# Weight block sums made by accumulating GpSimd transfers instead of VectorE additions

## What was changed

The four sums of each block are no longer VectorE instructions. SyncE loads the first term of S1, S2 and S4 straight from the weights in HBM into the operand's place (three more transfers of 256 KB a block, behind the pair's own two); S3 is summed in place in `raw`. GpSimd then issues four transfers of 256 KB a block that add the second term onto the first. ScalarE waits for these transfers' semaphores instead of VectorE's. S4 gets a second place, the loads of these phases are unrolled, and the load of the positions moves to a later point of GpSimd's program.

```diff
-        block_sums = {S1: (19, 16), S2: (14, 17), S4: (15, 15)}
+        block_sums = {S1: (19, 16), S2: (14, 17), S4: (15, 18)}
...
+        def first_term(name, i, m):
+            rows, cols = {S1: (0, 1), S2: (0, 0), S4: (1, 0)}[m]
...
+            v = W[r0:r0 + nk * P, i * 256 + cols * P:i * 256 + (cols + 1) * P].rearrange("(k p) n -> p k n", p=P)
+            return v[:, rows:nk:2, :]
...
                     for (ks, cs), src in source(name, i):
                         sp.dma_start(raw[:, q, ks, cs], src).then_inc(s_load[q], 16)
+                    if name in BLOCKED:
+                        for m in (S1, S2, S4):
+                            sp.dma_start(operand(n, m, KTS[name]), first_term(name, i, m)).then_inc(s_term[m][q], 16)
...
                 elif m in (S1, S2, S3, S4):
-                    act.wait_ge(sum_v.sem, sum_v.at(name, i, m))
+                    act.wait_ge(s_sum[m][n % 2], BLOCK_USE[name, i])
...
-            def operand_sum(name, i, m):
...
-                dve.tensor_tensor(operand(n, m, nk), a, b, ALU.add).then_inc(sum_v.sem, sum_v.mark(name, i, m))
...
+            def block_sums_of(name):
+                for i in range(4):
+                    n, nk, q, use = P0[name] + i, KTS[name], (P0[name] + i) % 2, BLOCK_USE[name, i]
+                    pool.wait_ge(s_load[q], LANDED[n])
+                    pool.wait_ge(s_term[S1][q], use)
+                    pool.dma_start(operand(n, S1, nk), quarter(n, 1, 1, nk), accum_op=ALU.add).then_inc(s_sum[S1][q], 16)
+                    pool.dma_start(operand(n, S3, nk), quarter(n, 0, 0, nk), accum_op=ALU.add).then_inc(s_sum[S3][q], 16)
+                    pool.wait_ge(s_term[S2][q], use)
+                    pool.wait_ge(s_sum[S1][q], use)
+                    pool.dma_start(operand(n, S2, nk), operand(n, S1, nk), accum_op=ALU.add).then_inc(s_sum[S2][q], 16)
+                    pool.wait_ge(s_term[S4][q], use)
+                    pool.wait_ge(s_sum[S2][q], use)
+                    pool.dma_start(operand(n, S4, nk), operand(n, S2, nk), accum_op=ALU.add).then_inc(s_sum[S4][q], 16)
```

More of the change, by code:

```diff
@@ L162 @@
 BEFORE_BLOCKED = {PHASES[_i][0]: PHASES[_i + 1][0] for _i in range(len(PHASES) - 1) if PHASES[_i + 1][0] in BLOCKED}
+BLOCK_USE = {}
+_used = [0, 0]
+for _name in (x for x, _, _ in PHASES if x in BLOCKED):
+    for _i in range(4):
+        _s = (P0[_name] + _i) % 2
+        _used[_s] += 16
+        BLOCK_USE[_name, _i] = _used[_s]
 A11, S1, S2, A12, S3, S4, A22 = range(7)
@@ L266, in build_program @@
         block_p = signal("s_block_product")
-        sum_v, op_a, op_v = signal("s_weight_block_sum"), signal("s_weight_block_hi"), signal("s_weight_block_lo")
+        op_a, op_v = signal("s_weight_block_hi"), signal("s_weight_block_lo")
+        s_term = {m: [sem(f"s_block_term{m}_in{q}") for q in range(2)] for m in (S1, S2, S4)}
+        s_sum = {m: [sem(f"s_block_sum{m}_made{q}") for q in range(2)] for m in (S1, S2, S3, S4)}
         seed_a, gone_v = signal("s_bank_seeded"), signal("s_block_evacuated")
@@ L405, in source @@
             return columns(A[W][l], i * 256 + c0)
+        def first_term(name, i, m):
+            rows, cols = {S1: (0, 1), S2: (0, 0), S4: (1, 0)}[m]
+            l, nk = int(name[-1] if name[0] == "d" else name[3]), KTS[name]
+            if name[0] == "d":
+                W, r0 = A["w_mlp_down"][0], l * D
+            else:
+                W, r0 = A["ffn" + name[1] + "_w_down_2"][l], sum(FFN_PARTS[:int(name[4])]) * P
+            v = W[r0:r0 + nk * P, i * 256 + cols * P:i * 256 + (cols + 1) * P].rearrange("(k p) n -> p k n", p=P)
+            return v[:, rows:nk:2, :]
         def v_out(t):
@@ L569, in load @@
                             load_params(sp, b)
-                loop_pairs(sp, name, load, unroll=P0[name] < 2)
+                loop_pairs(sp, name, load, unroll=P0[name] < 2 or name in BLOCKED)
             for t in range(NB):
@@ L2435, in evacuate @@
                     return dve.scalar_tensor_tensor(dst, bank[:, 0:HALF], sign * scale, dst, ALU.mult, ALU.add)
-                def next_sum(name, i, m):
-                    if i < 3:
-                        operand_sum(name, i + 1, m)
                 def next_lo(name, i, x):
@@ L2463, in blocks @@
                         operand_lo(name, i, A12)
-                        operand_sum(name, i, S4)
                     operand_lo(name, i, S3)
@@ L2470, in blocks @@
                     operand_lo(name, i, S4)
-                    if i:
-                        next_sum(name, i, S1)
                     evacuate(i, extra, 1, 1, -1.0, None).then_inc(gone_v.sem, gone_v.mark(name, i, "q22"))
                     operand_lo(name, i, A22)
-                    if i:
-                        next_sum(name, i, S3)
-                    else:
+                    if i == 0:
                         mix_lo(name, KTS[name] // 2 - 1, D14, last_mix(name))
@@ L2480, in blocks @@
                     next_lo(name, i, 0)
-                    if i == 0 and name[0] == "d":
-                        next_sum(name, i, S3)
-                    next_sum(name, i, S2)
                     dve.wait_ge(seed_a.sem, seed_a.at(name, i, "w"))
@@ L2493, in first_operands @@
             def first_operands(name, at_):
-                if at_ == -1:
-                    for m in (S1, S3, S2, S4):
-                        operand_sum(name, 0, m)
                 if at_ == 0:
@@ L2501, in first_operands @@
                     operand_lo(name, 0, S1)
-                    operand_sum(name, 1, S1)
-                    operand_sum(name, 1, S3)
                 if at_ == 2:
@@ L2609, in body @@
                                 operand_lo(down, 0, S1)
-                                operand_sum(down, 0, S2)
                             dve.wait_ge(square_a.sem, square_a.at(name, i, 0))
@@ L2614, in body @@
                             mix_lo(down, i, D12, mlp_mix(i))
-                            if last:
-                                operand_sum(down, 0, S4)
-                                operand_sum(down, 1, S1)
                         elif last:
@@ L2641, in body @@
                             mix_lo(down, i, kind_, mlp_mix(i))
-                        if i == NPAIR[name] - 2:
-                            operand_sum(down, 0, S1)
-                            operand_sum(down, 0, S3)
                 def squares(ins):
@@ L2712, in body @@
                             mix_lo(down, i // 2, kind_, ffn_mix(q))
-                    if down and i == NPAIR[name] - 2:
-                        first_operands(down, -1)
                     if name == "f1u00":
@@ L3315, in _ @@
             pool.dma_start(mem_in[:, :, :], A["mem_2"][0].rearrange("(t p) d -> p t d", p=P)).then_inc(s_mem, 16)
-            pool.dma_start(ang[4].bitcast(I32), A["positions_2"].to_broadcast([P, S])).then_inc(s_pos, 16)
-            for l in range(2):
+            def block_sums_of(name):
[11 more added lines that the diff above has]
+                    pool.dma_start(operand(n, S4, nk), operand(n, S2, nk), accum_op=ALU.add).then_inc(s_sum[S4][q], 16)
+            for p in range(3):
+                block_sums_of(f"down{p}")
+            for l in range(2):
+                block_sums_of(f"f1d{l}0")
+                block_sums_of(f"f1d{l}1")
+                if l == 0:
+                    pool.wait_ge(s_wlo, 2 * P0["f1u02"])
+                    pool.dma_start(ang[4].bitcast(I32), A["positions_2"].to_broadcast([P, S])).then_inc(s_pos, 16)
                 for (kind_, t, k), a in adds.items():
@@ L3332, in _ @@
                                 .then_inc(conv_p.sem, conv_p.mark("short", l, x))
+                block_sums_of(f"f2d{l}0")
+                block_sums_of(f"f2d{l}1")
 def constants():
```

## The computation

```
up = relu(hn @ w_mlp_up[l]);   h = h + (up * up) @ w_mlp_down[l]
x  = x + 0.5 * (silu(h @ w_gate) * (h @ w_up)) @ w_down      # four times, width 2816
```

## Baseline

| what | value |
|---|---|
| median of 3 runs | 3327.89 us (3325.21 to 3329.2) |
| span of the profiled execution | 3326.2 us |
| busy PE / PEld / DVE / ACT / POOL | 99% / 84% / 68% / 46% / 8% |
| DMA, mean | 94 GB/s, 314.16 MB; SyncE's queue 30.4%, GpSimd's 0.9% of 16 engines' span |
| chain that ended last | PE 88%, of it 63% at L790 and 13% at L839 |
| sums on VectorE, L2383 | 176, median 684 to 685 ns each |
| A12 conversions of two blocks in a row | begin at 1938.12 and 1948.10 us |

### Profiler output for the unedited kernel

The page is one execution under the profiler, slowest core; times in us unless marked ns, Lnnn a source line. Parts: engine busy times, 40 slices in busy tenths (PEclk is TensorE's granted clock), DMA queues, the critical chain, the costliest instruction groups (busy, mean ns, idle before and its releaser), DMA issues.

```text
span 3326.2 us, 46590 instructions
## 1 busy us (share of the span) xinstructions
PE 3285.6 (99%) x17274; PEld 2782.0 (84%) x17274; DVE 2270.7 (68%) x3605; ACT 1536.5 (46%) x2466; POOL 252.9 (8%) x302
## 2 busy tenths in 40 slices
PE   8999999999999999999999999999999999999999
PEld 6878888888998889878888898889887788888897
DVE  5777877567777767678754677467656976457574
ACT  4455434345544444445744444344434565444343
POOL 1000000000000000038200000000000760000000
PEclk9999999999999999999999999999999999999999
DMA  4333333233333333322222333333333222223332
GB/s 147 89 89 89 108 99 92 92 105 102 102 102 92 99 102 102 92 85 81 90 89 64 94 99 99 92 107 101 93 98 96 84 95 77 76 77 98 105 101 77
DMA packets 424784, 314.16 MB, mean 94 GB/s; under 512 B 15433, under 2 KB 421377, under 8 KB 424593
## 3 DMA queue, kind: packets, MB, share of 16 engines
q1 hardware_dynamic: 421264, 301.77, 30.4%
q0 software_dynamic: 2896, 8.49, 0.9%
q10 hardware_dynamic: 432, 1.38, 0.1%
HBM read 309.46 MB, written 2.13 MB: 94 GB/s over the span
## 4 chain that ended last, share of the span: by engine, by line
PE 88%; DVE 4%; issue 3%; POOL 3%; ACT 1%; DMA 0%; SPq 0%; DVEq 0%; POOLq 0%; ACTq 0%
PE G L790 63%; PE B L839 7%; PE G L839 6%; POOL arena L3326 2%; PE G L1051 2%; PE G L1004 1%; PE B L779 1%; PE G L731 1%; PE B L708 1%; PE B L680 1%; PE B L1051 1%; DVE w_lo L2352 1%; PE G L1070 1%; PE B L645 1%; PE G L779 0%
## 5 line engine op out<-in xcount | busy, mean ns | idle before, releaser
L1471 ACT ACTIVATE w_hi<-raw 128x1024 fp32r<-128x1024 f32 x421 | 445.7, 1059 | 868.3 <-PE G L790 792.3
L2352 DVE TENSOR_TENSOR w_lo<-raw,w_hi 128x1024 fp32r<-128x1024 f32 x422 | 522.8, 1239 | 443.2 <-ACT w_hi L1471 434.1
L790 PE MATMUL G<-y_hi,w_hi 128*128 128x512 f32 x1824 | 720.6, 395 | 1.5 <-DVE w_lo L2352 1.4
L790 PE MATMUL G<-y_hi,w_lo 128*128 128x512 f32 x1824 | 710.4, 389 | 0.0
L790 PE MATMUL G<-y_lo,w_hi 128*128 128x512 f32 x1824 | 710.1, 389 | 0.0
L790 PE MATMUL G<-xn_hi,w_hi 128*128 128x512 f32 x1504 | 591.9, 394 | 3.5 <-DVE w_lo L2352 3.5
L790 PE MATMUL G<-xn_hi,w_lo 128*128 128x512 f32 x1504 | 585.7, 389 | 0.0
L790 PE MATMUL G<-xn_lo,w_hi 128*128 128x512 f32 x1504 | 585.4, 389 | 0.0
L790 PEld LDWEIGHTS G<-y_hi,w_hi 128*128 128x128 f32 x1824 | 342.5, 188 | 81.8 <-issue 10.3
L790 PEld LDWEIGHTS G<-y_lo,w_hi 128*128 128x128 f32 x1824 | 342.5, 188 | 73.8 <-issue 4.3
L790 PEld LDWEIGHTS G<-y_hi,w_lo 128*128 128x128 f32 x1824 | 342.4, 188 | 71.9
(11 more groups left out here) (560 smaller groups left out, 5857.4 us busy)
## 6 DMA issues: line engine op xcount, KB each, us to landing
raw<-in_w_in SPq DMA_DIRECT2D x128, 512.0 KB, 4.5
raw<-in_ffn_w_gate SPq DMA_DIRECT2D x88, 512.0 KB, 4.0
raw<-in_ffn_w_up SPq DMA_DIRECT2D x88, 512.0 KB, 5.2
raw<-in_ffn_w_down SPq DMA_DIRECT2D x64, 512.0 KB, 4.0
raw<-in_w_mlp_up SPq DMA_DIRECT2D x32, 512.0 KB, 4.6
raw<-in_w_mlp_down SPq DMA_DIRECT2D x32, 512.0 KB, 4.0
raw<-in_xa_wkv SPq DMA_DIRECT2D x32, 512.0 KB, 4.3
raw<-in_w_out SPq DMA_DIRECT2D x24, 512.0 KB, 4.1
```

What stands on the lines that cost most here:

```text
L790: m = pe.matmul(bank[:, 0:n], a[:, k, kt, :], b[:, kt * S:kt * S + n], start=(kt == tiles[0] and t == 0), stop=(kt == tiles[-1] and t == 2))
L1471: act.activation(weights_part(w_hi, n + 1, k), raw_part(n + 1, k), ACT.Copy).then_inc(s_whi, 1)
L2352: dve.tensor_tensor(weights_part(w_lo, n + 1, k), raw_part(n + 1, k), weights_part(w_hi, n + 1, k).bitcast(F32), ALU.subtract).then_inc(s_ ...
```

## A guess before measuring

TensorE was taken to bound the kernel. Late operands, 4 to 5 us for the third block and 2 to 3 for the fourth, about 7 us a phase, 75 over eleven, gave 3400 us from about 3327, between 3340 and 3480.

## Timing with the edit

Run time went up by 4.5%.

The kernel takes 3475.25 us (median of 4 runs, 3472.33 to 3478.75) against 3326.55 us before, measured beside it: a ratio of 1.0449, 95% interval 1.0434 to 1.0463, slower by 148.7 us. The profiled execution's span is 3476.8 us, its mean granted TensorE clock 0.983 (0.997 before).

The account below looks back on a forecast made before the run.

Parts of the forecast that it names:

- What bounds the kernel: TensorE bounds these phases too, its block-product waits only 1.4 us; taking 120 us of additions off VectorE frees almost nothing.
- That the operands come late: In each phase, third block's S1 at 11, S2 at 16, S4 at 20 to 21 us after load: 4 to 5 late.
- the deadlines: Third block's S1, S2 and S4 needed some 11, 12 and 16.3 us after its load can start, 2.5 us leeway included.
- the first two blocks of a phase: First two blocks of each phase have a pair of the phase before as slack; no loss was counted for them.
- the price of a transfer beside others: In a block, load with first terms takes 6.2 us, an accumulating GpSimd transfer of 256 KB 4.5 to 5 us.
- The serial chain: Before three operands: load, S1, S2, S4, each waiting for the one before; about 7 us a phase, 75 us over eleven.
- The named way to the other side: Accumulating transfer lands in under 3 us, chain meets each deadline, time stays about 3327 us; within 0.2% was given 12%.

## Afterwards

### Why the prediction had the side right and the size wrong

**The main cause.** The change slows the kernel by 148.7 us (3326.55 to 3475.25) because it gives the 16 DMA engines, by the queues' shares, about 14 us of transfers in every block of 10 us of products; the weight sums come late, and TensorE waits. The run that shows it left the first-term loads out and let the four transfers of a block copy instead of accumulate, with their order and their waits kept: it took 3336.71 us, so 138.5 us went with the engines' work. What else the change altered, the unrolled loads, S4's second place and the moved load of the positions, stayed in that run and can account for 10 us at most. The share of the DMA engines in one phase was 0.29 before, 0.95 with the change, and 0.55 there. Either reduction alone gave about half: 3407.97 us without the first terms, 3402.36 us with copies. So the comparison of 14 us with 10 is no sharp line: with copies a block had about 9.4 us of transfers, and the kernel was still 74 us slower than before.

**What bounds the kernel: right.** TensorE's waits at these products were 1.4 us before, so nothing was to be won by taking 120 us of additions from VectorE. VectorE's busy time fell by 105 us, and no run was faster than before, not even the one with hardly any late operand.

**That the operands come late: right, and the deadlines roughly so.** The prediction let an operand be about 2.5 us late for ScalarE before TensorE stops (its own terms, three products of 1.43 us less 1.4 us for the conversions, give 2.9). In the run without first terms and with copies one conversion waited 2.90 us and TensorE was busy for the whole of that phase.

**The step that failed: the first two blocks of a phase, put at nothing.** The prediction added up about 7 us a phase, 4 to 5 for the third block and 2 to 3 for the fourth; the first two were to have a pair of the phase before as slack. From before to after, the distance from one block's first conversion to the next grew by 0.6 us after the first block, 4.5 after the second, 5.0 after the third and 3.1 after the fourth, in the mean of the eleven phases. The last two come to 8.1 us where the prediction had 7. The first two come to 5.1 us, 56 us over the eleven phases, and that is most of the 75 us by which 3400 us was short. In the one phase whose rows were read, the second block's S4, the last sum of its chain, was issued 3.1 us after the third block's load and landed 7.6 us later. In ten of the eleven phases this transfer took about 6 to 8 us until ScalarE could convert it; in the other one the second block's S2, issued just behind the load, took 7.5 us.

**What was wrong beneath it: the price of a transfer beside others.** The prediction took 4.5 to 5 us for an accumulating transfer and 6.2 us for the load with its first terms, each as if it had the engines for itself, and never added up what all of them ask in a block. (It also called the first terms half as much more again; three transfers of 256 KB behind a pair of 1 MB are three quarters as much.) Measured in that phase: an S4 with no other transfer beside it took 3.26 us, one beside the next pair's load 7.6 us, an S2 behind S3 and beside a load 7.56 us; the first terms that S1 needs came 7.9 us after the load's issue. The Trainium skill, in "DMA: Bandwidth & Descriptors", section "Issuing engines are not separate DMA queues", says that transfers begun by SyncE, ScalarE or GpSimd run on the same 16 DMA engines and interleave; the traces agree, 3.26 us against 7.6 for a transfer of the same kind and size. That the third block's loss came out as forecast is partly luck: its S2 and S4 came 20.8 and 24.8 us after the load's issue, 4 to 5 us later than the 16 and 20 to 21 of the prediction, but the second block had by then lost 4.1 us in this phase (8.9 to 13.0) and so moved the moment at which they were wanted.

**Accumulating costs more than copying.** The same 256 KB took 1.96 us of all engines in the mean when accumulated and 0.80 us when copied, worked out from the share of GpSimd's queue. The Trainium skill, in "Collectives: The Full Stack", section "The bandwidth ceiling: the fold count and why AG ≠ RS ≠ AR", says of collectives over a ring that ReduceScatter runs at about half of AllGather's rate, because its addition needs two source reads where a copy needs one; the ratio here, 2.4 for transfers within one core, has the same direction and is larger. How much of it is the second read and how much the smaller packets (336 against 80 in the mean) was not separated.

**Left out: the products themselves.** The prediction counted waits alone, 75 us. Waits grew by 95.0 us, and TensorE was busy another 55.0 us for the same instructions, 50.9 of them at the block products (442.4 to 493.3 us for the same 3696 instructions): after a wait it ran for a while at the lower clock, as the rows at the end show for one case. In the run without first terms and with copies, with few waits, TensorE was busy 3286.1 us, 0.5 more than before. Whether the kernel would be 55 us faster at the higher clock, or would only have waited longer for its operands, was not tried.

**The serial chain, which the prediction named as the cause: not the main one.** With the chain S1, S2, S4 and all its waits in place, but without first terms and with copies, only 10 us of the loss remained (3336.71 us; 6.0 us of it are waits of TensorE at the block products, the rest was not pursued). With S2 and S4 made from the loaded pair, so that no sum waits for another, the kernel took 3479.94 us, as long as with the chain; but transfers made so also cost the engines about 1.4 us a block more, an estimated 20 to 30 us, and a share of the chain of that size may hide behind it. With copies, where it could be seen, the chain cost 27 us: 3402.36 us with it, 3375.36 us without. Moving S3's transfer behind S2's, which leaves all bytes in place, made the kernel slower, 3495.53 us.

**The named way to the other side** was an accumulating transfer that lands in under 3 us. None did in the median (4.3 to 6.1 us by kind). Copies in their place landed in 2.8 to 3.3 us, and the kernel was still slower by 74 us, since the slow ones were those beside a load: there the third block's S2 took 6.4 us in the phase read.

### What to carry to other kernels

Before work is moved from a compute engine to DMA, add up the DMA engines' time in the stage, accumulating transfers at their own price, and compare it with the stage's length. Well below is what is wanted: about 6.6 us of transfers against 10 us of products cost 10 us over the run, 9.4 us cost 74. A mean share of 0.29 over the phase says little about room when the new transfers must land beside the loads that fill it. A transfer's time to landing read from a quiet stretch is a lower bound. And an engine that is not the bottleneck, here VectorE, has nothing to give.

### What the runs showed of the hardware

- A GpSimd transfer of 256 KB that accumulates within SBUF took 336 packets and 1.96 us of all 16 DMA engines in the mean of the change's four; the same as a copy 80 packets and 0.80 us.
- The price of the accumulating one depends on its source: where all four read quarters of the loaded pair it was 528 packets and 2.30 us. The mean of 336 and 1.96, half of them of that kind, leaves 144 packets and an estimated 1.6 us for one that reads a finished sum. A copy took 80 packets from either source.
- The granted TensorE clock fell after a wait. In the timeline of TensorE with the change it stands idle 3.98 us and then begins one product every 0.21 us instead of every 0.12:

```profile
2006.47 0.28 PE L862 MATMUL G<-xn_hi,w_lo 128*128 128x256 f32 x1
2010.73 0.36 PE L862 MATMUL G<-m_hi,w_hi 128*128 128x256 f32 x1 [3.98 <-ACT G L1653]
...
2011.41 0.42 PE L862 MATMUL G<-m_lo,w_hi 128*128 128x256 f32 x1
2011.63 0.42 PE L862 MATMUL G<-m_hi,w_lo 128*128 128x256 f32 x1
```

The windows view of the block products there (PE and PEld busy, clock, DMA share, which sums the packets' times and can pass 1, GB/s) shows the clock at its lower level, 1.2 GHz, and back at 2.4 GHz:

```profile
2011.00:2014.40 3.40, 3.40 (x19) 3.40 (x17) 0.51 1.11 187
2014.70:2019.40 4.70, 4.70 (x42) 4.70 (x40) 1.00 0.96 236
```
